# Additive block mask, output gate folded into w_out, and a resequenced start in an 8-core hybrid RG-LRU and block-attention layer

**Profiler page.** The page is one execution under the profiler, slowest core; times in us unless marked ns, Lnnn a source line. Parts: engine busy times, 40 slices in busy tenths (PEclk is TensorE's granted clock), DMA queues, the critical chain, the costliest instruction groups (busy, mean ns, idle before and its releaser), DMA issues.

```text
span 850.0 us, 21022 instructions; the slowest of 8 cores (844.2 to 850.0 us)
## 1 busy us (share of the span) xinstructions
PE 765.1 (90%) x7056; PEld 416.9 (49%) x7056; DVE 614.9 (72%) x1350; ACT 597.4 (70%) x789; POOL 269.9 (32%) x255
## 2 busy tenths in 40 slices
PE   0238999999999999999999999899999999999985
PEld 0214444454555555655555554445555555654542
DVE  1125588878878878787767787788878878788643
ACT  2003757766867787888999776668777778889970
POOL 7017316323550343211024227514641144201110
PEclk9999999999999999999999999999999999999997
DMA  8999905341103103132100323232202102020203
GB/s 156 198 224 168 211 8 83 68 149 53 73 27 124 27 12 115 41 111 77 51 26 20 113 78 90 76 100 77 74 26 76 51 27 76 2 101 2 100 26 125
DMA packets 24522, 68.95 MB, mean 81 GB/s; under 512 B 2145, under 2 KB 8417, under 8 KB 24418
## 3 DMA queue, kind: packets, MB, share of 16 engines
q1 hardware_dynamic: 14546, 52.14, 18.7%
q0 software_dynamic: 9872, 15.47, 12.2%
HBM read 66.28 MB, written 16.78 MB: 98 GB/s over the span
## 4 chain that ended last, share of the span: by engine, by line
PE 78%; ACT 5%; DVE 5%; DMA 4%; issue 4%; POOL 2%; another core or an unknown queue 1%; DVEq 0%; ACTq 0%; SPq 0%; POOLq 0%
PE W L376 23%; PE W L522 13%; PE W L385 12%; PE OB L502 8%; PE S L480 7%; DMA KV<-w_ada 3%; PE W L404 3%; ACT PT L612 2%; PE W L451 2%; PE W L396 2%; PE W L368 2%; PE W L409 2%; PE W L425 1%; POOL PT L911 1%; DMA PT<-x 1%
## 5 line engine op out<-in xcount | busy, mean ns | idle before, releaser
L376 PE MATMUL W<-HT,WI 128*128 128x512 bf16 x1024 | 242.3, 382 | 10.8 <-DMA WI<-w_in 8.2
L612 ACT ACTIVATE PT<-S 128x1024 bf16<-128x1024 f32 x224 | 222.6, 1022 | 25.4 <-PE OB L502 13.0
L911 POOL TENSOR_TENSOR PT<-PT,CB 128x512 bf16<-128x512 bf16 x64 | 79.2, 1238 | 297.5 <-ACT PT L608 297.3
L376 PEld LDWEIGHTS W<-HT,WI 128*128 128x128 bf16 x1024 | 95.0, 98 | 117.7 <-issue 20.0
L899 POOL TENSOR_TENSOR RSC<-SM 128x8 bf16<-128x8 f32 x64 | 109.6, 1712 | 124.2 <-DVE SM L678 124.0
L385 PE MATMUL W<-WI,HT 128*128 128x512 bf16 x512 | 120.1, 379 | 0.0
L502 PE MATMUL OB<-KV,PT 128*128 128x65 bf16 x2176 | 109.7, 194 | 7.9 <-POOL PT L911 3.7
L502 PEld LDWEIGHTS OB<-KV,PT 128*128 128x128 bf16 x2176 | 88.8, 97 | 49.3 <-issue 30.0
L545 ACT ACTIVATE SQ<-W 128x512 bf16<-128x512 f32 x64 | 38.1, 596 | 62.9 <-PE W L376 54.9
L385 PEld LDWEIGHTS W<-WI,HT 128*128 128x128 bf16 x512 | 47.3, 97 | 51.0 <-issue 1.7
L522 PE MATMUL W<-WO,YL 128*128 128x512 bf16 x256 | 67.1, 385 | 1.7 <-ACT YA L599 1.3
(11 more groups left out here) (128 smaller groups left out, 1283.1 us busy)
## 6 DMA issues: line engine op xcount, KB each, us to landing
X<-x SPq DMA_DIRECT2D x63, 512.0 KB, 4.2
out<-X SPq DMA_DIRECT2D x32, 512.0 KB, 2.6
WI<-w_in POOLq DMA_DIRECT2D x6, 1024.0 KB, 61.7
KV<-w_ada POOLq DMA_DIRECT2D x8, 512.0 KB, 20.8
WO<-w_ada POOLq DMA_DIRECT2D x8, 256.0 KB, 87.4
WO<-w_out POOLq DMA_DIRECT2D x1, 2048.0 KB, 18.3
QP<-con SPq DMA_DIRECT2D x1, 573.0 KB, 12.0
DW<-dwc POOLq DMA_DIRECT2D x1, 512.0 KB, 67.3
```

What stands on the lines that cost most here:

```text
L376: o = e.matmul(wb(st)[:, :], WI[:, kt, ft * 128:(ft + 1) * 128], HT[:, kt, :], start=(kt == 0), stop=(kt == 7))
L612: e.activation(PT[:, g % 2, :], S[g % 2][:, :], AF.Exp).then_inc(a_ex.sem, a_ex.tick(g))
L911: e.tensor_tensor(p, p, bcast(TRI, [[0, 2], [0, 2], [1, 128]]), ALU.mult).then_inc(g_tri.sem, g_tri.tick(H))
```

**Timings so far.**

| what | value |
|---|---|
| time, median of 3 runs | 852.07 us (850.83 to 852.16) |
| the profiled execution's own time | 851.57 us |
| its span on the slowest core | 850.0 us (cores: 844.2 to 850.0) |
| PE busy | 765.1 us (90%) |
| DVE busy | 614.9 us (72%) |
| ACT busy | 597.4 us (70%) |
| POOL busy | 269.9 us (32%) |
| mean granted TensorE clock of the slowest core | 0.992 |
| PE busy in 0 to 85 us | 32.6 of 85 us |
| PE busy in 85 to 750 us | 647.9 of 665 us |
| PE busy in 750 to 850 us | 84.6 of 100 us |
| DVE L867, output tile times gate, x64 | 44.1 us, mean 689 ns |
| DVE L837, selection times q, x96 | 59.6 us, mean 638 ns |
| POOL L911, 128x512 bf16 product, x64 | 79.2 us, mean 1238 ns |
| DMA w_out, one load, issue to landing | 18.3 us |

**Task.**

```python
shift, scale, gate = split(silu(c) @ w_ada + b_ada)
h = rms_norm(x, norm_g) * (1 + scale) + shift
xl, gl, q, k, v, ga = split(h @ w_in)          # 1024 -> 6 x 512
y_lru = rg_lru(conv(xl)) * silu(gl)
q, k = rms_norm(q, gq), rms_norm(k, gk)        # 8 heads of 64
# a query in block j (of 8 blocks of 256 tokens) sees its own block, causally, and the 3 past
# blocks of highest q . mean(k); softmax over all of these together
y_att = moba_attention(q, k, v) * silu(ga)
out = x + gate * (concat(y_lru, y_att) @ w_out)
```

**Change tried.**

- The selection becomes an additive mask: UNS holds 0 for a selected and -1e30 for an unselected past block, is transposed once per block B (8 steps `mt` in place of 16), and for each late past block two matmuls (one per head of the pair, 64 rows, 512 columns, a column of the identity as broadcast weights) add its row onto the scores in PSUM. `es`, `nvs`, `cr`, the buffers QP and NVS, their constants and DVE's work for them are gone.
- The gate is multiplied into w_out on GpSimd (`ws`, 16 products of 128x512 for each sequence); w_out is loaded again for sequence 1 once its last use in sequence 0 is over. DVE finishes an output tile by one addition from PSUM.
- At the start, the v columns of w_in come as eight loads of 128 rows and are waited for one by one; up to three v tiles of token tile 0 advance together by rows of w_in. The x tiles are no longer held back behind w_ada, and the loads of the gate's bias and of the first residual tiles come later.
- All four order strings are new. PE's begins with tr, tr, ada, tr, tr, zv, zv, zv, zk, zk (before: tr, tr, ada, tr, tr, zk, zk).

```diff
-    QP = sb("QP", [128, 2, 7, 256], BF16)
...
-    UNS = sb("UNS", [128, 2, 2, 128], BF16)
+    UNS = sb("UNS", [128, 2, 128], BF16)
...
+    G1 = sb("G1", [128, 1024], F32)
...
+            elif k == "zv" and n == 0:
+                run = [st] + [t for t in v_follow if v_follow[t] == st]
+                for t in run:
+                    gw(w, t)
+                    w.wait_ge(d_w, wn("tr", 0, t[2] // 2 * 2))
+                    w.wait_ge(d_w, wn("tr", 0, t[2] // 2 * 2 + 1))
+                for kt in range(8):
+                    w.wait_ge(ld_v[kt], 0)
+                    for t in run:
+                        o = e.matmul(wb(t)[:, :], HT[:, kt, t[2] * 128:(t[2] + 1) * 128], WI[:, kt, 2048:2560],
+                                     start=(kt == 0), stop=(kt == 7))
+                        if kt == 7:
+                            o.then_inc(p_w.sem, p_w.tick(wnum[t]))
...
-            elif k == "nvs":
-                nt = 10 if n % 4 == 2 else 14
-                for u in range(4):
-                    w.wait_ge(a_w, wnum["zv", n, u])
-                w.wait_ge(g_con, "ones")
-                w.wait_ge(g_con, "cb2")
-                for t in range(nt):
-                    o = e.matmul(wb(st)[0:112, 0:260], CB[:, C_ONES4 + 7 - t // 2:C_ONES4 + 119 - t // 2],
-                                 VR[:, t, i * 260:(i + 1) * 260], start=(t == 0), stop=(t == nt - 1))
-                o.then_inc(p_w.sem, p_w.tick(wnum[st]))
...
-                w.wait_ge(d_sel, i // 2)
+                w.wait_ge(d_sel, i)
                 for qt in range(2):
-                    o = e.transpose(w16(st)[:, qt * 128:(qt + 1) * 128], UNS[:, qt, i % 2, :], IDENT)
-                o.then_inc(p_w.sem, p_w.tick(wnum[st]))
-            elif k == "es":
-                H, i0 = n, i
-                r0 = H % 2 * 64
-                w.wait_ge(a_w, wn("mt", 0, H // 2))
-                w.wait_ge(g_con, "cb2")
-                for ii in range(min(2, (H // 4) % 8 - i0)):
-                    o = e.matmul(wb(st)[:, ii * 256:(ii + 1) * 256],
-                                 CB[r0:r0 + 48, C_ESEL + (i0 + ii) * 128:C_ESEL + (i0 + ii + 1) * 128],
-                                 UNST[r0:r0 + 48, H // 2 % 2, :], start=True, stop=True)
-                o.then_inc(p_w.sem, p_w.tick(wnum[st]))
-            elif k == "cr":
-                H, hp = i, i % 4
-                r0 = H % 2 * 64
-                w.wait_ge(a_w, wn("mt", 0, H // 2))
-                w.wait_ge(d_nvs, (H // 8, 1))
-                w.wait_ge(d_ob, H - 1)
-                for qt in range(2):
-                    o = e.matmul(OB[:, qt * 130:(qt + 1) * 130], UNST[r0:r0 + 48, H // 2 % 2, qt * 128:(qt + 1) * 128],
-                                 NVS[r0:r0 + 48, hp, :], start=(qt == 0), stop=False)
-                o.then_inc(p_cr.sem, p_cr.tick(H))
+                    o = e.transpose(w16(st)[:, qt * 128:(qt + 1) * 128], UNS[:, qt, :], IDENT)
+                o.then_inc(p_w.sem, p_w.tick(wnum[st]))
...
-                if j >= 4 and b < j:
-                    w.wait_ge(d_w, wn("es", H, b // 2 * 2))
-                q = QP[:, H % 2, b, :] if (j >= 4 and b < j) else QR[:, B % 4, hp, :]
+                masked = j >= 4 and b < j
+                if masked:
+                    w.wait_ge(a_w, wn("mt", 0, B))
+                q = QR[:, B % 4, hp, :]
                 for slot in range(2):
                     t = b * 2 + slot
                     q0 = 128 if (b == j and slot) else 0
                     c0 = slot * 256
                     kk = KR[:, t // 4, hp, (t % 4) * 128:(t % 4 + 1) * 128]
-                    e.matmul(S[g % 2][:, c0:c0 + 256 - q0], kk[0:64, :], q[0:64, q0:256], start=True, stop=True)
-                    o = e.matmul(S[g % 2][:, 512 + c0:512 + c0 + 256 - q0], kk[64:128, :], q[64:128, q0:256],
-                                 start=True, stop=True)
+                    for hl in range(2):
+                        r = slice(hl * 64, hl * 64 + 64)
+                        o = e.matmul(S[g % 2][:, hl * 512 + c0:hl * 512 + c0 + 256 - q0], kk[r, :], q[r, q0:256],
+                                     start=(slot == 0), stop=(slot == 1 and not masked))
+                if masked:
+                    for hl in range(2):
+                        r = hl * 64
+                        c = r + hp * 8 + b
+                        o = e.matmul(S[g % 2][:, hl * 512:(hl + 1) * 512], bcast(CB[r:r + 64, c:c + 1], [[0, 128]]),
+                                     bcast(UNST[r:r + 64, B % 2, :], [[0, 2], [1, 256]]), start=False, stop=True)
                 o.then_inc(p_qk.sem, p_qk.tick(g))
...
-                w.wait_ge(ld_wo, 0)
...
+                    w.wait_ge(g_wo, (B // 8, kt))
                     lhs = YL[:, B // 2 % 2, kt, c0:c0 + 128] if kt < 4 else YA[:, kt - 4, qt * 128:(qt + 1) * 128]
...
-                v1 = OT[0:112, 0:260].rearrange("p (h n) -> p h n", h=2)
-                hs = NVS[0:112, i * 2:i * 2 + 2, :]
-                w.wait_ge(p_w, m)
-                w.wait_ge(*ot_read)
-                w.wait_ge(p_cr, n * 8 - 1)
-                e.tensor_tensor(v1, wb(st)[0:112, 0:260].rearrange("p (h n) -> p h n", h=2),
-                                bcast(CB[0:112, C_NBM:C_NBM + 130], [[0, 2], [1, 130]]), ALU.mult).then_inc(d_w.sem, d_w.tick(m))
-                w.wait_ge(d_w, m)
-                e.tensor_copy(hs, v1).then_inc(d_nvs.sem, d_nvs.tick((n, i, 0)))
-                w.wait_ge(d_nvs, (n, i, 0))
-                e.tensor_tensor(hs[32:48, :, :], v1[32:48, :, :], hs[32:48, :, :], ALU.subtract)
-                e.tensor_tensor(hs[96:112, :, :], v1[96:112, :, :], hs[96:112, :, :], ALU.subtract).then_inc(d_nvs.sem, d_nvs.tick((n, i)))
-                ot_read = (d_nvs, (n, i))
...
-                    un = UNS[:, qt].rearrange("p a (h c) -> p (a h) c", h=2)
-                    sel = t1[:, qt * 64:(qt + 1) * 64].rearrange("p (h l i) -> p h l i", l=2, i=8)[:, :, :, 0:j]
-                    e.tensor_copy(un[:, :, 16:32].rearrange("p h (l i) -> p h l i", i=8)[:, :, :, 0:j], sel)
-                    for half in range(2):
-                        o = e.tensor_scalar(un[:, :, half * 32:half * 32 + 16].rearrange("p h (l i) -> p h l i", i=8)[:, :, :, 0:j],
-                                            sel, -1.0, 1.0, ALU.mult, ALU.add)
+                    for hl in range(2):
+                        o = e.tensor_scalar(
+                            UNS[:, qt, hl * 64:hl * 64 + 32].rearrange("p (h i) -> p h i", i=8)[:, :, 0:j],
+                            t1[:, qt * 64:(qt + 1) * 64].rearrange("p (h l i) -> p h l i", l=2, i=8)[:, :, hl, 0:j],
+                            -NEG, NEG, ALU.mult, ALU.add)
                 o.then_inc(d_sel.sem, d_sel.tick(B))
                 ot_read = (d_sel, B)
-            elif k == "es":
-                H, i0 = n, i
-                j, hp, B = (H // 4) % 8, H % 4, H // 4
-                ni = min(2, j - i0)
-                w.wait_ge(p_w, m)
-                if H >= 2:
-                    w.wait_ge(p_qk, G0[H - 1] - 1)
-                w.wait_ge(st_g1, 0)
-                w.wait_ge(d_w, wn("bc", B // 2, hp))
-                e.tensor_tensor(QP[:, H % 2, i0:i0 + ni, :], bcast(QR[:, B % 4, hp, :], [[0, ni], [1, 256]]),
-                                wb(st)[:, 0:ni * 256].rearrange("p (i n) -> p i n", i=ni), ALU.mult) \
-                    .then_inc(d_w.sem, d_w.tick(m))
...
-                w.wait_ge(*ot_read)
-                w.wait_ge(d_w, wn("gate", 0, 3))
-                if B >= 8:
-                    w.wait_ge(ld_gate, 1)
-                e.tensor_tensor(OT[:], wb(st)[:, :], GATE[:, nh * 512:(nh + 1) * 512], ALU.mult).then_inc(d_w.sem, d_w.tick(m))
-                w.wait_ge(d_w, m)
                 w.wait_ge(ld_x[1 + a], ("r", B, a))
-                e.tensor_tensor(xr, OT[:], xr, ALU.add).then_inc(d_ot.sem, d_ot.tick((B, i)))
-                ot_read = (d_ot, (B, i))
+                e.tensor_tensor(xr, wb(st)[:, :], xr, ALU.add).then_inc(d_w.sem, d_w.tick(m))
...
+        for kt in range(8):
+            e.dma_start(out=WI[:, kt, 2048:2560], in_=win_d[kt * 128:(kt + 1) * 128, 2048:2560]) \
+                .then_inc(ld_v[kt].sem, ld_v[kt].tick(0))
+        for c in (3, 2, 5, 0, 1):
...
-                w.wait_ge(p_w, wn("gate", 0, 3))
-                e.dma_start(out=WO[:], in_=wout_d.rearrange("(k p) n -> p k n", p=128)).then_inc(ld_wo.sem, ld_wo.tick(0))
+                w.wait_ge(p_w, wn("ou", 7, 3) if n else wn("gate", 0, 3))
+                e.dma_start(out=WO[:], in_=wout_d.rearrange("(k p) n -> p k n", p=128)).then_inc(ld_wo.sem, ld_wo.tick(n))
+            elif k == "ws":
+                w.wait_ge(ld_wo, n)
+                w.wait_ge(d_w, wn("gate", 0, 3))
+                for nh in range(2):
+                    p = WO[:, i, nh * 512:(nh + 1) * 512]
+                    o = e.tensor_tensor(p, p, (G1 if n else GATE)[:, nh * 512:(nh + 1) * 512], ALU.mult)
+                o.then_inc(g_wo.sem, g_wo.tick((n, i)))
...
```

(120 more changed lines are left out.)

42 lines of the change are left out of this document (6 added, 36 removed).

**After the run.** About level: a run takes 0.34% more time than it did.

The changed kernel takes 854.63 us (median of 10 runs) beside 852.0 us for the kernel before on the same chip (10 runs): a ratio of 1.0034, 95% interval 1.0018 to 1.005. It is slower by 0.3%; 842 us were forecast, and 854.63 lies inside the range that was given, but on the other side of the kernel before. The profiled execution took 856.73 us.

The account below looks back on a forecast made before the run. Loads were taken to bound the kernel before 85 us and PE from there to 750 us. The terms summed as 852 + 4 - 6 - 7 = 843 us, likeliest 842, range 830 to 856 us.

Parts of the forecast that it names:

- w_out's second load and its products lie between two output blocks, and I expect the new orders to cover them: Between two output blocks: second load (18.3 us) and 32 GpSimd products (about 40 us) expected covered, nothing in the sum.
- PE gets about 4 us more work: On PE: 352 added mask matmuls cost 38 us, removed matmuls and transposes save about 34 us.
- the feared 38 us: On PE: strongest way to slower, a pair's two mask matmuls run one behind the other, ending at about 880 us.
- At the start I count 7 us: Before 85 us: three v tiles (5.2 us) fill PE's wait for k weights, which land some 2 us earlier.
- Of PE's idle after 85 us I expect 6 to go, about 1 of it in the last output tiles: After 85 us: buffers come free earlier, so 6 of PE's roughly 33 us of idle go.
- the sum of 843 us: Whole kernel: 852 + 4 (PE work) - 6 (PE idle) - 7 (start); likeliest put at 842 us.

**Why the prediction was wrong.**

The forecast was 842 us and faster at 0.76; measured was 854.63 us beside 852.0, slower by 0.34%. Main cause: the loads of w_out and the products on GpSimd were counted as covered, and they are not. Both loads collide with x tiles that have a single buffer and for which PE waits, and the 32 products stand in the way of DVE and of GpSimd's own queue. With a second x buffer and the products cut to one column (which leaves the gate out of nearly the whole output) the changed kernel takes 838.49 us where the kernel before takes 850.41 (ratio 0.986), 14.8 us below the change as made; with the buffer alone its ratio is 0.997, with the products cut alone 0.9979. The second buffer wasn't tried in the kernel before; that its gain here comes from the collisions is read from where it falls: PE's idle time and lost clock shrink around the two loads (130 to 150 us: 4.9 to 2.5 us idle) and not between 200 and 500 us (3.9 and 4.0).

Point by point:

- "w_out's second load and its products lie between two output blocks, and I expect the new orders to cover them". This is the step that decided the sign: the term was put at nothing. It looked at whether the output blocks wait for w_out, and they hardly do. What was not asked is what else runs meanwhile: an x load took 9.80 us instead of 3.6 beside the first load, a store 13.04 instead of 2.7 and an x load 7.28 beside the second, and PE stood still for 3.8 and 6.2 us on the slowest core. The first load is not in the prediction at all: the kernel before has it too, but 2.2 us behind the x load; the new PE list brings it forward by 12.6 us, to 3 us ahead of it. With the gate left on DVE it collides just the same (x load 9.82 us), and there the second x buffer takes the ratio from 1.0018 to 0.9969, 4.2 us. Of the products only their length was counted (1.24 us each, 40 us in sum, measured 1.16 to 1.60 in the median), as time on an idle engine. Beside them the LRU's operations on DVE took 1.08 instead of 0.69 us and its scan 2.00 instead of 1.28 us, and with the x tiles out of the way PE waited up to 3.0 us for work that stood behind products in GpSimd's queue.
- "PE gets about 4 us more work" (38 us of mask matmuls against 34 us removed). The half on the new matmuls was right: a pair of mask matmuls of 512 columns holds PE for 0.22 us, so the feared 38 us for running them one behind the other did not come. But the 4 us more did not show either. PE's busy time rose by 2.0 us on the slowest core, with a mean clock of 0.984 instead of 0.992; in the kernel without collisions and products its median over the cores is 758.1 us where before it is 762.8, 4.7 us less. Part of it is in what was removed: two correction matmuls of 130 columns held PE for 0.21 us and were counted by columns at 0.11, which makes an estimated 3 us for the 32 pairs. How the rest divides over the mask and the new orders is open.
- "At the start I count 7 us". PE's idle time in the first 80 us fell by 6.5 us (51.2 to 44.7), for the reason given: three v tiles run from 46 us on, and the k weights come 2.5 us earlier. Of this 1.0 us of idle time comes back between 80 and 130 us, in a wait for the last columns of w_in (1.4 to 3.4 us on the eight cores) and short waits for other engines. So the term was right in size, but it did not reach the end: with the gate back on DVE and the second x buffer the kernel is only 2.6 us faster than before (0.9969), as the new step lists wait more between 130 and 200 us (7.1 us idle instead of 2.4) and the second buffer makes the wait for w_in longer.
- "Of PE's idle after 85 us I expect 6 to go, about 1 of it in the last output tiles". It went where nothing collides, 6.8 us in sum: 3.1 us between 200 and 500 us, 1.1 between 560 and 800 us, and 2.6 at the end (12.0 to 9.4), as one addition replaces two operations for each of the last tiles. The rest turned round: idle time rose by 1.0, 3.8, 5.6 and 4.7 us in 80 to 130, 130 to 150, 150 to 200 and 500 to 560 us. Over all, PE's idle time after 80 us rose by 8.2 us. Without collisions and products it fell, but by 1.4 us only.
- A term that was missing: the clock. After the stall at 135 to 139 us all eight cores show a granted clock under 1 between 130 and 150 us (0.83 or 0.91 over the 20 us, so part of it at 1.2 instead of 2.4 GHz); before, none did. Eight matmuls of 512 columns took 3.6 us there instead of 1.9. Over the whole kernel the mean granted clock of the cores went from 0.996 to 0.991, and the slowest core, which is the metric, had 0.984. With the x tile loaded early the clock of that stretch is 1.00 on all cores.

So the sum of 843 us was near what the kernel does without its side effects (838.49 beside 850.41), but partly by luck: the start came as counted, while the idle time that went was smaller than forecast and PE's busy time fell instead of rising.

The price of each part, with the x tiles loaded early: the folded gate without its products saves 1.09% (0.9969 to 0.986, 9.3 us) against the gate on DVE, and the products take 1.10% back (0.986 to 0.997, 9.4 us). Folding the gate, as it is made here, is worth nothing, and without the second x buffer it costs 0.16% (1.0018 to 1.0034, intervals overlapping). The folding itself is worth 9.3 us, then, 4.5 us of it as idle time at the end (12.2 to 7.7), where the forecast had about 1 us; the products spend it.

The Trainium skill's page "SBUF — State Buffer", section "Who interferes with whom", states that a DVE instruction with two SBUF inputs contends with a GpSimd instruction that reads SBUF, and one with at most one SBUF input does not, outside certain fast modes. The traces agree: scan, products and sums on two SBUF inputs were 1.55 to 1.74 times as long beside the 16 products, the operation with an input in PSUM was not (681 ns beside 684). The section calls the port pair that the two engines share an exclusive lock; how the delay is made up no run here shows.

The Trainium skill's page "DMA: Bandwidth & Descriptors", section "Queues, rings and completion order", has each DMA engine take packets in turn from the queues that have work. The trace agrees as far as it goes: the x load is slowed to 9.80 us and not held until w_out's 21 us are over.

**What to carry to other kernels.**

Work that is moved to an idle engine or an idle queue is free only if what runs beside it shares nothing: list the transfers and the operations in that stretch, and ask which has a single buffer behind which the bounding engine stands. When two causes sit in one stretch, taking away either shows little (here 4.7 and 5.5 us, together 14.8), so test them together before judging one. A gain at a start that waits for loads is settled only when the last of these loads has come. And a new list of steps moves transfers that the change itself doesn't touch: compare the issue time of each transfer before and after.

**What the runs showed of the hardware.**

- GpSimd products on SBUF operands lengthen DVE operations with two SBUF inputs from 0.69 to 1.08 us and a scan from 1.28 to 2.00 us, while DVE operations with one input in PSUM keep their 0.68 us; the products themselves took 1.60 us in the median beside a busy DVE and 1.16 us in sequence 1.
- A pause of PE of 2.4 to 4.1 us (at 131 to 139 us, by core) was followed by a fallen clock on all eight cores, at a place where no core had one before; with the pause taken away by an earlier x load the clock stayed at 1.00.
- One load of w_out (4 MB in DRAM, 2 MB in SBUF) on GpSimd's queue stretched a 512 KB x load on SyncE's queue from 3.6 to 9.80 us and a store from 2.7 to 13.04 us.
